# The opening of a two-block kernel: modulation rows by quarters in place of halves, and two weight slots split earlier

### Which function is being tuned?

```python
def rms_norm(x, w):
    y = x * lax.rsqrt(jnp.mean(x * x, axis=-1, keepdims=True) + EPS)
    return y * w

def modulate(x, w, shift, scale):
    return rms_norm(x, w) * (1 + scale[:, None, :]) + shift[:, None, :]

def swiglu(h, w13, w2):
    g, u = jnp.split(jnp.einsum('bsd,df->bsf', h, w13), 2, axis=-1)
    return jnp.einsum('bsf,fd->bsd', jax.nn.silu(g) * u, w2)

c_act = jax.nn.silu(c)
mod = (jnp.einsum('bd,dn->bn', c_act, w_ada[l]) + b_ada[l]).reshape(b, N_SUB, 3, D_MODEL)
h = modulate(x, norm_w[l, 0], mod[:, 0, 0], mod[:, 0, 1])
x = x + 0.5 * mod[:, 0, 2][:, None, :] * swiglu(h, ffn_w13[l, 0], ffn_w2[l, 0])
```

### What does the change do?

The opening works on four quarters of two tiles each. `rows_pe` makes products of 256 columns in place of 512 and a quarter takes two loads of 1 MB; the host lays the first 8 MB of `ada` out to match. A quarter's result is 256 wide, its turn has two products (four records), and its bias and gain cover two tiles. TensorE's list interleaves a quarter's rows and turn with the products of the tiles before it. SyncE issues slots 0 and 1 behind the second `praw` load and slot 2 behind the fourth. ScalarE's split of slot 2 stands behind the high parts of tiles 2 and 3.

In the SwiGLU's first pairs, ScalarE splits slot 3 ahead of the first silu and slot 4 right behind it (before: slot 3 behind it, slot 4 behind the first `sH`), and VectorE splits slots 3 and 4 ahead of the first three `ada_sum` steps (before: slot 3 alone). Warming products are 5, 3 and 10 in place of 3, 2 and 4.

```diff
     ADA_TILES.append(ADA_TILES[-1] + KD * len(_vs))
-ADA_R = [6]
+ADA_R = [7]
 for _vs in ADA_GROUPS:
...
             n = len(vs)
-            dve.wait_ge(ada_t, c + 3)
+            dve.wait_ge(ada_t, c + 5)
             dve.wait_ge(ada_r, ADA_R[c])
...
-        def rows_pe(pe, half, g):
-            pe.wait_ge(s_praw[4 * half + g], 16)
-            for q in range(4):
-                v, k = q // 2, 2 * g + q % 2
-                last = pe.matmul(ps[32 * q:32 * q + 32, ROWS_AT[half], :], cwide[:, k, :], praw[:, 8 * half + k, v * T:v * T + T],
-                                 start=g == 0, stop=g == 3, skip_group_check=True, tile_position=(0, 32 * q))
-            if g == 3:
+        def rows_pe(pe, q, g):
+            pe.wait_ge(s_praw[2 * q + g], 16)
+            for u in range(2):
+                for part in range(4):
+                    v, j = part // 2, part % 2
+                    last = pe.matmul(ps[32 * part:32 * part + 32, ROWS_AT[q % 2], 0:2 * P], cwide[:, 4 * g + 2 * u + j, :],
+                                     praw[:, 4 * q + 2 * g + u, j * T + v * 2 * P:j * T + (v + 1) * 2 * P],
+                                     start=g == 0 and u == 0, stop=g == 1 and u == 1, skip_group_check=True, tile_position=(0, 32 * part))
+            if g == 1:
                 last.then_inc(s_rows, 1)
-        def turn_rows_pe(pe, half):
-            pe.wait_ge(s_copied, half + 1)
-            if half:
-                pe.wait_ge(ada_r, 2)
-            for c in range(4):
-                last = pe.matmul(ps[:, 6, 8 * half + 2 * c:8 * half + 2 * c + 2], prow[:, half, c * P:(c + 1) * P], pick_row[:, :],
+        def turn_rows_pe(pe, q):
+            pe.wait_ge(s_copied, q + 1)
+            if q:
+                pe.wait_ge(ada_r, 2 * q - 1)
+            for c in range(2):
+                last = pe.matmul(ps[:, 6, 4 * q + 2 * c:4 * q + 2 * c + 2], prow[:, q % 2, c * P:(c + 1) * P], pick_row[:, :],
                                  start=True, stop=True, skip_group_check=True)
...
+        def quarter_pe(pe, q):
+            for g in range(2):
+                rows_pe(pe, q, g)
+            turn_rows_pe(pe, q)
         def first_pe(pe):
             pe.wait_ge(ffn_mul, 1)
-            halves_pe(pe, (0, 1), range(4))
-            for g in range(4):
-                rows_pe(pe, 1, g)
-            turn_rows_pe(pe, 1)
-            halves_pe(pe, (2,), range(4))
-            halves_pe(pe, (0, 1), range(4, KD))
-            halves_pe(pe, (2,), range(4, KD))
+            halves_pe(pe, (0, 1), range(0, 2))
+            quarter_pe(pe, 1)
+            halves_pe(pe, (0, 1), range(2, 4))
+            quarter_pe(pe, 2)
+            halves_pe(pe, (2,), range(0, 4))
+            halves_pe(pe, (0, 1), range(4, 6))
+            quarter_pe(pe, 3)
+            halves_pe(pe, (2,), range(4, 6))
+            halves_pe(pe, (0, 1), (6,))
+            halves_pe(pe, (2,), (6,))
+            for u in range(3):
+                halves_pe(pe, (u,), (7,))
             pe.wait_ge(ffn_mul, 2)
...
                 q = at(p, g, 3)
-                if not isinstance(g, int) or s + 6 * g > s0:
+                opening = i == 0 and isinstance(g, int) and g == 0
+                if opening and p == 0:
+                    split_hi(act, s + 1 + LEAD)
+                elif not isinstance(g, int) or s + 6 * g > s0 and not (opening and p == 1):
                     split_hi(act, s + LEAD, g, 6)
...
                 act.activation(sil, ps[:, 2 * (p % 3), :], ACT.Silu).then_inc(sil_done, 1)
-                split_hi(act, s + 1 + LEAD, g, 6)
+                split_hi(act, s + 1 + LEAD + (opening and p == 0), g, 6)
                 act.wait_ge(ffn_mul, KF * i + q + 4)
...
             def pair(p, g, s, q, between=None):
-                if not isinstance(g, int) or s + 6 * g > s0:
-                    split_lo(dve, s + LEAD, g, 6)
-                split_lo(dve, s + 1 + LEAD, g, 6)
+                opening = i == 0 and isinstance(g, int) and g == 0 and s < s0 + 4
+                if opening and s == s0:
+                    split_lo(dve, s + 1 + LEAD)
+                    split_lo(dve, s + 2 + LEAD)
+                elif opening:
+                    split_lo(dve, s + 1 + LEAD)
+                else:
+                    if not isinstance(g, int) or s + 6 * g > s0:
+                        split_lo(dve, s + LEAD, g, 6)
+                    split_lo(dve, s + 1 + LEAD, g, 6)
                 if between:
...
                 if isinstance(n, int) and n in ADA_TILES:
-                    dve.wait_ge(ada_t, ADA_TILES.index(n) + 2)
+                    dve.wait_ge(ada_t, ADA_TILES.index(n) + 4)
                     dve.tensor_scalar(aacc[:, :], araw[:, k % ADA_RING, :], f, None, ALU.mult).then_inc(ada_step, 1)
...
                 sp.dma_start(praw[:, 2 * d:2 * d + 2, :], ada[2 * d:2 * d + 2].rearrange("u p n -> p u n")).then_inc(s_praw[d], 16)
-                for u in range(RING) if d == 3 else ():
+                for u in {1: (0, 1), 3: (2,)}.get(d, ()):
                     sp.dma_start(raw[:, u, :], ws[u]).then_inc(loaded[u], 16)
...
-        def rows_act(act, half):
-            act.wait_ge(s_rows, half + 1)
-            act.activation(prow[:, half, :], ps[:, ROWS_AT[half], :], ACT.Copy).then_inc(s_copied, 1)
+        def rows_act(act, q):
+            act.wait_ge(s_rows, q + 1)
+            act.activation(prow[:, q % 2, 0:2 * P], ps[:, ROWS_AT[q % 2], 0:2 * P], ACT.Copy).then_inc(s_copied, 1)
...
             split_hi(act, 1)
-            norm_high_act(act, 0, mod[:, 0:8], range(4), between=lambda e: split_hi(e, 2))
-            rows_act(act, 1)
-            norm_high_act(act, 0, mod[:, 0:8], range(4, KD))
+            norm_high_act(act, 0, mod[:, 0:8], range(0, 2))
+            for q in range(1, 4):
+                rows_act(act, q)
+                norm_high_act(act, 0, mod[:, 0:8], range(2 * q, 2 * q + 2))
+                if q == 1:
+                    split_hi(act, 2)
             ffn_act(act, 0, S_FFN1, 0)
...
             pe.wait_ge(s_cact, 3)
-            for g in range(3):
-                rows_pe(pe, 0, g)
+            rows_pe(pe, 0, 0)
             norm_pe(pe, 0, 4)
+            warm_pe(pe, 5)
+            rows_pe(pe, 0, 1)
             warm_pe(pe, 3)
-            rows_pe(pe, 0, 3)
-            warm_pe(pe, 2)
             turn_rows_pe(pe, 0)
-            warm_pe(pe, 4)
+            warm_pe(pe, 10)
             ffn_pe(pe, 0, S_FFN1, 0)
...
-        def first_gain_dve(dve, half):
-            ks = slice(4 * half, 4 * half + 4)
+        def first_gain_dve(dve, q):
+            ks = slice(2 * q, 2 * q + 2)
             dst = mod[:, 0:16].rearrange("p (v j) -> p v j", j=8)[:, :, ks]
-            dve.wait_ge(ada_t, half + 1)
-            dve.tensor_tensor(dst, ps[:, 6, 8 * half:8 * half + 8].rearrange("p (c v) -> p v c", v=2), dst,
-                              ALU.add).then_inc(ada_r, 2 if half == 0 else 3)
-            dve.wait_ge(ada_r, 2 if half == 0 else 6)
+            dve.wait_ge(ada_t, q + 1)
+            dve.tensor_tensor(dst, ps[:, 6, 4 * q:4 * q + 4].rearrange("p (c v) -> p v c", v=2), dst, ALU.add).then_inc(ada_r, 1)
+            dve.wait_ge(ada_r, 2 * q + 1)
             op = dve.scalar_tensor_tensor(gain[:, ks], mod[:, 8:16][:, ks], 1.0, col("norm_w", 0, 8)[:, ks], ALU.add, ALU.mult)
-            op.then_inc(ada_r if half == 0 else gain_done, 1)
+            op.then_inc(ada_r if q < 3 else gain_done, 1)
...
             dve.wait_ge(rs_step, 2)
-            dve.wait_ge(ada_r, 3)
-            norm_part_dve(dve, 0, mod[:, 0:8], 0, 4, between=lambda e: [split_lo(e, n) for n in range(2)])
-            split_lo(dve, 2)
-            first_gain_dve(dve, 1)
-            dve.wait_ge(gain_done, 1)
-            norm_part_dve(dve, 0, mod[:, 0:8], 4, KD)
+            dve.wait_ge(ada_r, 2)
+            norm_part_dve(dve, 0, mod[:, 0:8], 0, 2, between=lambda e: [split_lo(e, n) for n in range(2)])
+            for q in range(1, 4):
+                first_gain_dve(dve, q)
+                dve.wait_ge(ada_r, 2 * q + 2) if q < 3 else dve.wait_ge(gain_done, 1)
+                norm_part_dve(dve, 0, mod[:, 0:8], 2 * q, 2 * q + 2)
+                if q == 1:
+                    split_lo(dve, 2)
             ffn_dve(dve, 0, S_FFN1, 0)
...
-    first = a1[:2].reshape(2, KD, P, 2, D // 2).transpose(3, 1, 2, 0, 4).reshape(16, P, D)
+    first = a1[:2].reshape(2, KD // 2, 2, P, 4, D // 4).transpose(4, 1, 3, 2, 0, 5).reshape(16, P, D)
     ada = np.concatenate([first] + [packed(vs, w_vec) for vs in ADA_GROUPS])
```

### What did one profiled run look like?

One profiled execution on the slowest core, in us unless ns is written; L12 is line 12 of the kernel. 1 busy time (PEld: TensorE's weight loads), 2 busy tenths in 40 slices (PEclk: granted clock), 3 DMA queues, 4 the chain that ended last, 5 costly groups with the idle time before them and its releaser, 6 DMA issues. The chain is left out here.

```text
span 2278.4 us, 38411 instructions
## 1 busy us (share of the span) xinstructions
PE 2239.0 (98%) x14842; PEld 1849.2 (81%) x14842; DVE 1469.0 (64%) x1954; ACT 936.6 (41%) x1538; POOL 436.0 (19%) x531
## 2 busy tenths in 40 slices
PE   7999999999999999999999999999999999999998
PEld 5888888677788788888888888888888887788887
DVE  5666544756444766644557777767677678757767
ACT  4322322644433332233435555444444554542234
POOL 0111000000000111100033444433334344101102
PEclk9999999999999999999999999999999999999999
DMA  7776643221233666643221112212112121223232
GB/s 301 247 233 219 202 148 102 79 83 56 65 101 94 217 225 222 217 124 102 88 79 48 59 55 66 66 57 65 57 57 64 59 64 59 62 85 98 86 93 74
DMA packets 70340, 255.07 MB, mean 112 GB/s; under 512 B 7600, under 2 KB 7856, under 8 KB 70192
## 3 DMA queue, kind: packets, MB, share of 16 engines
q1 hardware_dynamic: 52048, 186.87, 26.0%
q0 software_dynamic: 18144, 66.08, 8.7%
HBM read 250.83 MB, written 2.10 MB: 111 GB/s over the span
## 5 line engine op out<-in xcount | busy, mean ns | idle before, releaser
L320 DVE TENSOR_TENSOR wl<-raw,wh 128x1024 fp32r<-128x1024 f32 x331 | 419.2, 1267 | 407.3 <-ACT wh L315 404.0
L324 PE MATMUL ps<-hH,wh 128*128 128x512 f32 x1640 | 655.7, 400 | 4.1 <-issue 2.3
L326 PE MATMUL ps<-hH,wl 128*128 128x512 f32 x1640 | 639.7, 390 | 0.0
L325 PE MATMUL ps<-hL,wh 128*128 128x512 f32 x1640 | 638.8, 389 | 0.0
L315 ACT ACTIVATE wh<-raw 128x1024 fp32r<-128x1024 f32 x331 | 348.2, 1053 | 228.2 <-PE ps L326 223.3
L324 PEld LDWEIGHTS ps<-hH,wh 128*128 128x128 f32 x1640 | 307.9, 188 | 72.3 <-issue 9.7
L326 PEld LDWEIGHTS ps<-hH,wl 128*128 128x128 f32 x1640 | 307.9, 188 | 66.1
L325 PEld LDWEIGHTS ps<-hL,wh 128*128 128x128 f32 x1640 | 308.3, 188 | 63.2 <-issue 3.4
L734 POOL DMA_DIRECT2D araw<-in_ada x120 | 63.7, 531 | 823.8 <-DVE aacc L748 385.6
L2070 POOL TENSOR_TENSOR XR<-XR,fp 128x512 f32<-128x512 f32 x112 | 148.8, 1329 | 288.8 <-ACT KQ L1748 233.6
L748 DVE SCALAR_TENSOR_TENSOR aacc<-araw,cols,aacc 128x1024 f32<-128x1024 f32 x115 | 147.4, 1282 | 9.2 <-DVE aacc L748 1.2
(11 more groups left out here) (409 smaller groups left out, 3649.5 us busy)
## 6 DMA issues: line engine op xcount, KB each, us to landing
raw<-in_ws SPq DMA_DIRECT2D x331, 512.0 KB, 3.5
araw<-in_ada POOLq DMA_DIRECT2D x120, 512.0 KB, 4.8
praw<-in_ada SPq DMA_DIRECT2D x8, 1024.0 KB, 16.8
xin<-in_x SPq DMA_DIRECT2D x2, 1024.0 KB, 8.5
out_x<-xout SPq DMA_DIRECT2D x3, 512.0 KB, 2.6
cin<-in_ctx POOLq DMA_DIRECT2D x1, 1024.0 KB, 5.3
mask<-in_mask POOLq DMA_DIRECT2D x1, 512.0 KB, 3.6
traw<-in_dfts POOLq DMA_DIRECT2D x1, 512.0 KB, 4.0
```

The source lines that it names most:

```text
L320: dve.tensor_tensor(wl[:, j, :], raw[:, j, :], wh[:, j, :].bitcast(F32), ALU.subtract).then_inc(lo_ready, 1)
L324: pe.matmul(o, a_hi, b_hi, start=start, stop=False, **kw)
L325: pe.matmul(o, a_hi, b_lo, start=False, stop=False, **kw)
L326: return pe.matmul(o, a_lo, b_hi, start=False, stop=stop, **kw)
```

### What were the times without the change?

| | |
|---|---|
| median of 3 executions | 2280.18 us (2280.03 to 2280.57) |
| the profiled execution: its time, its span | 2280.09 us, 2278.4 us |
| TensorE busy | 2239.0 us, 98% of the span |
| VectorE, ScalarE, GpSimd busy | 1469.0, 936.6, 436.0 us |
| first weight product starts | at 29.27 us |
| seventh slot (slot 6) multiplied | by 76.87 us, when its silu starts |

### What happened to the run time?

About level: a run takes 0.23% more time than it did.

| | before | after |
|---|---|---|
| median (range) of 14 executions each | 2280.61 us (2280.03 to 2281.59) | 2285.67 us (2283.64 to 2287.31) |
| the profiled execution: time, span | 2280.09, 2278.4 us | 2286.37, 2284.7 us |

The ratio is 1.0023, with an interval of 1.0016 to 1.0030: the changed kernel is slower by 5.1 us. The forecast was 2286.4 (2283.0 to 2289.2). That it is slower is clear; the interval (3.6 to 6.8 us) does not tell whether by more than the 0.2% (4.56 us) to which the prediction's chances refer.

What follows compares the result with a forecast made beforehand. TensorE was taken as the bound from slot 6 on. Slot 6 came 4.8 us later, gains of 2.3 and 1.23 included, plus 1.5 for the clock: 2280.1 + 6.3 = 2286.4 us, range 2283.0 to 2289.2.

Steps and rivals of the forecast that it cites:

- The start: Opening up to the first weight product: new load order and quarters bring it 2.3 us earlier, at 27.0.
- A quarter's loop: From first row product to normalized tile: 5.2 us, rows 1.98; holes of 2.3 before tile 2, 0.95 before tile 6.
- the rival in which they don't: Row passes of 256 columns don't shrink: three quarters cost 1.72 more each on TensorE, 2291.6 us; chance 0.08.
- The clock: TensorE's clock falls to half behind quarter 1's hole, from about 36.4, costing 1.5 us; a little likelier than not.
- was hidden behind VectorE: Opening of the kernel before: its clock fall behind 29.50 goes with the change, but was hidden, so nothing counted.
- The sum: Whole kernel: slot 6 6.3 us later, everything behind it moving along, 2280.1 + 6.3 = 2286.4 us.
- The fourth slot: Slot 3 on TensorE waits 1.3 us for its split, since interleaving tile 7 leaves only six products after slot 0.
- The seventh slot: Slot 6 waits 1.9 us: the chain from slot 3's split through table, silus and sums takes 20.65 us.
- the second rival: Slot 6 is in time, say by table loaded while ScalarE waits for slot 0: 2283.0 or 2284.5 us; chance 0.15.
- The table: Silu's table load on ScalarE: 1.28 us; by the skill's drain rule the chain to slot 6 is 1.4 longer; chance 0.05.
- The loop is hidden: Rival: TensorE has products covering the loops before tiles 2 and 6, keeping early start and slot 4's wait: 2276.5 us; chance 0.05.

Runs made afterwards that it cites:

- e5: Changed kernel with slot 2's products with tiles 0 and 1 put in the first hole, its splits moved earlier; 2283.43 us, ratio 1.0016 to the kernel before.
- e3: Changed kernel with eight warming products in the hole between quarter 1's turn and tile 2; 2283.39 us, ratio 1.0018 to the kernel before.
- e4: Changed kernel with the silu's table loaded ahead of slot 3's split, in ScalarE's wait for slot 0; 2283.39 us, ratio 1.0016 to the kernel before.
- e11: e9 with eight warming products in each of its two holes; 2283.20 us, ratio 1.0016 to the kernel before.
- covered kernels: e7, e8, e10 and e12: quarters with each loop behind products TensorE has anyway; ratios 0.9980 to 0.9988 to the kernel before.
- e9: Changed kernel with tiles 6 and 7 in the order of before, slot 2 taking tiles 4 to 7 last; 2287.30 us, ratio 1.0032 to the kernel before.
- e8: e7 with the silu's table loaded ahead of slot 3's split; 2274.72 us, ratio 0.9980 to the kernel before.
- e7: Changed kernel with quarter 1's rows and turn ahead of the first weight product, later rows ahead of ready products; 2276.54 us, ratio 0.9988 to the kernel before.
- e10: e7 with the splits and table as in the kernel before; 2276.96 us, ratio 0.9988 to the kernel before.
- e12: The same kernel as e8, timed once more on another chip; 2275.10 us, ratio 0.9980 to the kernel before.

### Why was the prediction right, and where its steps were off?

**The start.** Right: 2.32 earlier against 2.3. The norm's sums at 17.99 and the first weight product at 26.50 lie 0.4 to 0.5 ahead of the forecast's 18.4 and 27.0, as the last add of squares does.

**A quarter's loop.** Right. Rows take 1.93 (forecast 1.98), so passes shrink with their columns, and the rival in which they don't is out. From the first row product to tile 2 it is 35.31 - 30.27 = 5.04 against 5.2. The hole was 1.99 against 2.3, that of tile 6 0.50 against 0.95. Filling the hole with work is worth 2.23 at slot 6 (e5), of which 1.61 is the clock's (e3).

**The clock.** It fell in the profiled execution, from 36.5 (forecast 36.4), and e3 shows its price as 1.61 against 1.5. But that it fell in this execution is partly luck, and "a little likelier than not" was the right way to put it: e4 has the same lists up to the hole and the same 1.31 of 3.30 busy, and kept its clock. So the forecast was of something that can differ between executions. The times fit that. After's spread over 3.7 us, before's over 1.6, and e11's, with both holes warmed, over 1.3. Of after's fourteen executions the four with a mean granted clock of 0.999 are the four fastest (2283.64 to 2284.55), and the other ten, at 0.998 or 0.997, took 2285.27 to 2287.31, the profiled one among them. In e4 the four at 0.999 took 2281.58 to 2281.79, the profiled one among them, and the other seven 2282.96 or more. That mean is taken over the whole span, and the clock also falls far behind the opening (last section), so it ties the time to the clock but not to this hole alone. The Trainium skill ("TensorE: Matmul & The Clock Gate", Part 1: The HAM clock gate) says that the gate's count does not restart with the kernel, so that the same kernel meets it at another point each time. By that rule a hole of this size gives a chance of a fall and not a certain one, and e4 beside after agrees.

One reading beside it was wrong: that the fall behind 29.50 in before "was hidden behind VectorE". The covered kernels show that about 1.0 of it was not. The sum does not suffer, because it takes both slot 6 times from the start of the span, but a change that loses this fall has 1.0 to win there.

**The fourth slot.** The size was right (slot 3 waits 1.20, forecast 1.3), the reason only half. The prediction said that the wait is "what the interleaving of tile 7 gives up". With the order put back the wait does go (e9, e11), but the hole before tile 6 grows from 0.50 to 1.99: whichever order stands, one of two waits is uncovered, and the order gives up nothing. What had been lost is cover as such, six products for quarter 3's loop and slot 3's split together. e8, where the loops are hidden elsewhere, has neither wait.

**The seventh slot.** The mechanism was right, and this is the term that was mis-sized most: a wait of 1.04 against 1.9. The chain from slot 3's split (56.58) to slot 6 (76.66) took 20.08 against 20.65. Nearly all of the difference is one step: from `wl` to line 646 it is 65.12 - 60.53 = 4.59 in the first pair, not the 5.12 taken from a later pair, because the first of its three sums has nothing to add to and is a `TENSOR_SCALAR` of 0.75 where the others take 1.3. The other 0.3 is TensorE, which reached slot 6 that much later than summed. That the wait can be taken away by the table's place, as the second rival had it, e4 shows: 1.19 shorter, wait gone. In after itself the table stood where the prediction put it, and the rival did not come about.

**The table.** Load 57.66 to 58.94, silu at 58.95. The rule of the Trainium skill ("ScalarE: Activation LUTs", What ACT_TABLE_LOAD costs) counts a drain of about 1.38 beside the load; between load and silu it would have put silu at 60.3. This trace does not agree: the gap is 0.01 behind the load and 0.02 ahead of it (the split ends at 57.64), and 1.28 is the whole price here.

**The loop is hidden.** Not in after. e7 is the kernel for which that rival's condition holds, and it is 0.12% faster than before; the rival's 2276.5 stood for 0.16%.

**The sum.** Slot 6 was forecast 6.3 later and came 5.96 later by the common mark, the terms off by up to 0.9, their sum by 0.3. That is closer than the terms deserve: up to slot 0's end the two holes were 0.8 shorter than forecast, and the rows, turns and products between them 0.9 longer. The profiled pair's difference of 6.28 is nearer still, but by chance: after's mark came 0.45 earlier and its rest took 0.8 longer, both in places where nothing was changed. The medians' 5.1 says as much: right to one us, not to a tenth.

### What carries over to other kernels?

When a stage is cut finer to start sooner, count how often its loop through the other engines now has to be hidden, and from where each gets its cover; here 2.3 us at the start cost 8.3 behind it, and quarters with covered loops were 0.12% faster than the halves, with the table moved as well 0.20%, of which about 1 us is a clock that stayed whole. Cover moved from one wait to another wins nothing. Put a table load in front of the wait that precedes its use, and size a chain step by its own instructions, not by the like step of a later iteration.

### What did the runs show of the hardware that was not expected?

- A hole of 1.99 us with 1.31 of 3.30 us busy was followed by half clock in one execution (after) and by full clock in another (e4). A second hole, with 1.55 of 3.30 busy ahead of it, was followed by half clock over two stretches (e9, 53.3 to 60.1).
- The loads of x and their squares, which no kernel here changes, end anywhere from 16.5 to 18.5 us after the span's start, and the part from slot 6 to the end takes 2207.1 to 2209.2 us. In a comparison of single profiles that is as much as most of the terms above. Part of the second spread is the clock's again: in ten of the fourteen profiled executions it falls to 0.50 once more behind an idle time of 2.25 us for line 324, between 1950 and 1975 us (not in e3, e4, e9 and e11). The piece of TensorE's list behind that wait then takes 8.6 us in place of 7.1, and after a shorter wait that follows 0.4 to 0.8 of it are left.
- The covered kernels have among the longest rests (2208.2 to 2209.2), and of 5.03 us won at slot 6 only some 4.4 reach the median. They all have this late fall of the clock, and in three of the four TensorE waits near 2084 us for VectorE's residual sum (1.0 in e10, 0.6 in e12, 0.2 in e8), a wait that no other profiled execution has. What is left of the spread, up to one us between slot 6 and 1950 us, is open.
